# Two transformer blocks in float32: the high and low part of the activations in one matmul of the feed-forwards' first weights

**Profiler page.** The page is one execution under the profiler, slowest core; times in us unless marked ns, Lnnn a source line. Parts: engine busy times, 40 slices in busy tenths (PEclk is TensorE's granted clock), DMA queues, the critical chain, the costliest instruction groups (busy, mean ns, idle before and its releaser), DMA issues.

```text
span 3279.1 us, 54915 instructions
## 1 busy us (share of the span) xinstructions
PE 3103.6 (95%) x23323; PEld 2925.9 (89%) x23323; DVE 2129.8 (65%) x2566; ACT 1377.3 (42%) x1682; POOL 307.6 (9%) x255
## 2 busy tenths in 40 slices
PE   5799998998899999999998999999999999999998
PEld 1488778998889999999998999999998989899897
DVE  6689997777677555554687776666455745545455
ACT  2232223443344343434555564554434544434443
POOL 4545652000000000000000000000000100000000
PEclk8899999999999999999999999999999999999999
DMA  8855458868768666666555555545565556666664
GB/s 299 270 161 154 146 173 271 279 218 262 256 198 274 181 185 185 181 185 182 179 175 157 167 170 176 148 149 161 174 192 168 174 186 187 188 191 185 189 186 154
DMA packets 311506, 632.46 MB, mean 193 GB/s; under 512 B 30096, under 2 KB 34816, under 8 KB 310624
## 3 DMA queue, kind: packets, MB, share of 16 engines
q1 hardware_dynamic: 298496, 618.74, 60.5%
q10 hardware_dynamic: 11904, 5.61, 0.6%
q0 software_dynamic: 864, 4.60, 0.4%
HBM read 624.66 MB, written 4.21 MB: 192 GB/s over the span
## 4 chain that ended last, share of the span: by engine, by line
PE 69%; DVE 6%; DMA 6%; ACT 2%; issue 2%; ACTq 0%; DVEq 0%
PE PS L854 19%; PE PS L855 19%; PE PS L856 19%; PE PS L867 4%; PE PS L869 4%; PE PS L868 4%; DMA raw<-in_w_in 2%; DVE wlo L1650 2%; ACT whi L2157 2%; DVE aacc L1639 1%; DMA raw<-in_w_out 1%; DMA raw<-in_w_proj_attn 1%; DMA raw<-in_w_ff 1%; DMA raw<-in_w_proj_ssm 1%; DVE F L1394 1%
## 5 line engine op out<-in xcount | busy, mean ns | idle before, releaser
L854 PE MATMUL PS<-R,whi 128*128 128x256 f32 x6848 | 1972.5, 288 | 78.9 <-DVE wlo L1650 42.7
L855 PE MATMUL PS<-R,whi 128*128 128x256 f32 x6848 | 1951.5, 285 | 0.0
L856 PE MATMUL PS<-R,wlo 128*128 128x256 f32 x6848 | 1950.8, 285 | 0.0
L1650 DVE TENSOR_TENSOR wlo<-raw,whi 128x1024 fp32r<-128x1024 f32 x983 | 1239.6, 1266 | 968.7 <-ACT whi L2157 966.9
L2157 ACT ACTIVATE whi<-raw 128x1024 fp32r<-128x1024 f32 x983 | 1035.4, 1058 | 1406.7 <-PE PS L856 849.8
L854 PEld LDWEIGHTS PS<-R,whi 128*128 128x128 f32 x6848 | 1328.1, 194 | 123.2 <-issue 58.4
L855 PEld LDWEIGHTS PS<-R,whi 128*128 128x128 f32 x6848 | 1329.2, 194 | 1.2 <-issue 1.0
L856 PEld LDWEIGHTS PS<-R,wlo 128*128 128x128 f32 x6848 | 1328.2, 194 | 0.0
L867 PE MATMUL PS<-whi,R 128*128 128x512 f32 x512 | 199.7, 390 | 0.0
L869 PE MATMUL PS<-wlo,R 128*128 128x512 f32 x512 | 199.3, 389 | 0.0
L868 PE MATMUL PS<-whi,R 128*128 128x512 f32 x512 | 199.2, 389 | 0.0
(11 more groups left out here) (346 smaller groups left out, 1667.2 us busy)
## 6 DMA issues: line engine op xcount, KB each, us to landing
raw<-in_w_in SPq DMA_DIRECT2D x295, 512.0 KB, 3.8
raw<-in_w_ff SPq DMA_DIRECT2D x256, 512.0 KB, 4.5
raw<-in_w_ada SPq DMA_DIRECT2D x175, 512.0 KB, 5.0
raw<-in_w_mlp_up SPq DMA_DIRECT2D x128, 512.0 KB, 3.7
raw<-in_w_mlp_down SPq DMA_DIRECT2D x128, 512.0 KB, 4.8
raw<-in_w_out SPq DMA_DIRECT2D x64, 512.0 KB, 4.9
raw<-in_w_rnn_proj SPq DMA_DIRECT2D x32, 512.0 KB, 3.8
raw<-in_w_attn_proj SPq DMA_DIRECT2D x32, 512.0 KB, 4.7
```

Of the source, the lines that this page charges most:

```text
L854: pe.matmul(o, whi[:, s, c:c + P], x.operand.hi(k), start=first, stop=False, skip_group_check=True)
L855: pe.matmul(o, whi[:, s, c:c + P], x.operand.lo(k), start=False, stop=False, skip_group_check=True)
L856: t = pe.matmul(o, wlo[:, s, c:c + P], x.operand.hi(k), start=False, stop=end, skip_group_check=True)
L1650: v.tensor_tensor(wlo[:, i % SPN, :], words(j), whi[:, i % SPN, :].bitcast(F32), ALU.subtract).then_inc(lo_done, 1)
```

**Starting point.**

| | before |
|---|---|
| time, median of 3 runs | 3275.33 us (3267.19 to 3278.85) |
| profiled execution, its own time | 3280.39 us |
| profiled execution, span | 3279.1 us |
| TensorE matmul busy | 3103.6 us (95%), 23323 instructions |
| VectorE busy | 2129.8 us (65%) |
| ScalarE busy | 1377.3 us (42%) |
| granted TensorE clock, mean | 0.979 |
| moved by DMA | 632.46 MB, mean 193 GB/s |

**Computes.**

```python
# first block
h2 = rms_norm(x, norm_mlp_g[l]) * (1.0 + sc2) + sh2
x = x + g2 * (jnp.square(jax.nn.relu(h2 @ w_ff1[l])) @ w_ff2[l])
# second block
h = rmsnorm(x, norm_mlp_pre[l])
u = jnp.square(jax.nn.relu(h @ w_mlp_up[l]))
x = x + rmsnorm(u @ w_mlp_down[l], norm_mlp_post[l])
```

**Modification.** In the `ff1` panels (all but panels 1 and 3 of the 32, counted from 0), the two matmuls that share the high part of a weight tile become one of 512 columns, whose moving operand is the high part of the activations beside the low part. Its result fills a bank: one half holds the products with the high part, the other those with the low part. The product with the weights' low part is added to the first half. A panel so takes four banks in place of two, and the two halves are added when they are read out: ScalarE copies one out of PSUM, VectorE adds the other, then takes relu and square in one instruction. `ff1` panels alternate between banks 0 to 3 and 4 to 7, the second-weight panels go round four pairs of banks, and the token sums and the transposes of x in the second block (`stats4b`, `turn_x`, `turned_x`, `token_factors`) move from the first `ff1` panels of that block to a place behind its first round of `ff1` panels. (A hunk that only renames semaphores is left out.)

```diff
@@ -34,6 +34,8 @@
 NWIDE = 56
 SSM0 = 11
 STRIDE = 7
+
+ONE_SUM = (1, 3)
 MAGIC = 12582912.0
 TWO_PI = 2.0 * math.pi
 GELU_C = 0.7978845608028654
@@ -125,6 +127,11 @@
         o = self.blocks[k // 8] * 4096 + 2048 + (k % 8) * T
         return self.R[:, o:o + n * T]
 
+    def both(self, k):
+
+        o = self.blocks[k // 8] * 4096
+        return self.R[:, o:o + 4096].rearrange("p (h k n) -> p h k n", h=2, k=8)[:, :, k % 8, :]
+
 
 class Panel:
 
@@ -134,6 +141,9 @@
         self.operand, self.ready, self.freed = operand, ready, freed
 
         self.by_token = by_token
+
+        self.two_sums = name == "ff1" and i not in ONE_SUM
+        self.banks = 4 if self.two_sums else 2
         self.ids = list(range(first, first + units))
 
     @property
...
@@ -378,11 +388,15 @@
     for i in range(4):
         panel("w_out", i, w2("w_out"), 0, 16, i * 512, mg, lambda k: (mg_ready, k // 4 + 1), (evac_v["res1"], i + 1))
 
+    def hidden_freed(j):
+
+        return (evac_v["hid"], j + 1 - sum(i in ONE_SUM for i in range(j))) if j not in ONE_SUM else (evac_a["hid"], j + 1)
+
     def ffn(W1, W2, src, ready, hidden, c0, name2, freed2):
         for ch in range(4):
             for i in range(4):
                 j = c0 + 4 * ch + i
-                panel("ff1", j, W1, 0, 16, ch * 2048 + i * 512, src, ready, (evac_a["relu"], j + 1))
+                panel("ff1", j, W1, 0, 16, ch * 2048 + i * 512, src, ready, hidden_freed(j))
             for i in range(4):
                 panel(name2, 4 * ch + i, W2, ch * 16, 16, i * 512, hidden,
                       lambda k, j=c0 + 4 * ch: (hid_ready, j + k // 4 + 1), (freed2, 4 * ch + i + 1), name2 == "o")
@@ -414,7 +428,12 @@
     ends = {x.last: x for x in panels}
     place = {id(x): n for n, x in enumerate(panels)}
     for x in panels:
-        x.bank = 2 * (place[id(x)] % 2)
+        if x.name == "ff1":
+            x.bank = 4 * (x.i % 2)
+        elif x.name == "o" or x.name == "ff2" and x.i < 12:
+            x.bank = 2 * (x.i % 4)
+        else:
+            x.bank = 2 * (place[id(x)] % 2)
 
     def passed(name, i):
 
@@ -525,7 +544,7 @@
 
     def tensor_program():
 
-        free = {4: None, 5: None, 6: None, 7: None}
+        free = {b: (h_ready, 8) if b < 4 else None for b in range(8)}
 
         def wait_bank(b):
             if free[b] is not None:
@@ -815,8 +834,7 @@
                     t = pe.transpose(PS[:, bank, m * P:m * P + P], xr3[:, 4 * q + m, i * P:i * P + P], ident[:, :])
                 t.then_inc(f_turned, 1)
                 free[bank] = (f_copied, j + 1)
-                for e in range(4):
-                    yield
+                yield
 
         def main(n):
             if n < 0:
@@ -829,8 +847,12 @@
             x = panel_of[n]
             u = x.ids.index(n)
             if u == 0:
-                at = place[id(x)]
-                pe.wait_ge(*(panels[at - 2].freed if at >= 2 else (h_ready, 8)))
+                mine = range(x.bank, x.bank + x.banks)
+                for b in mine:
+                    if b == x.bank or free[b] != free[b - 1]:
+                        wait_bank(b)
+                for b in mine:
+                    free[b] = x.freed
             pe.wait_ge(lo_done, n + 1)
             s = n % SPN
             if x.by_token:
@@ -846,11 +868,16 @@
                 if x.ready(k) != asked:
                     asked = x.ready(k)
                     pe.wait_ge(*asked)
-                bank = x.bank + m // 2
-                o = PS[:, bank, (m % 2) * T:(m % 2) * T + T]
+                bank = x.bank + m * x.banks // 4
                 end = u == x.units - 1 and (c, k, m) == [t for t in todo if t[2] == m][-1]
                 first = u == 0 and bank not in begun
                 begun.add(bank)
+                if x.two_sums:
+                    pe.matmul(PS[:, bank, :].rearrange("p (h n) -> p h n", h=2), whi[:, s, c:c + P], x.operand.both(k),
+                              start=first, stop=end, skip_group_check=True)
+                    t = pe.matmul(PS[:, bank, 0:T], wlo[:, s, c:c + P], x.operand.hi(k), start=False, stop=end, skip_group_check=True)
+                    continue
+                o = PS[:, bank, (m % 2) * T:(m % 2) * T + T]
                 pe.matmul(o, whi[:, s, c:c + P], x.operand.hi(k), start=first, stop=False, skip_group_check=True)
                 pe.matmul(o, whi[:, s, c:c + P], x.operand.lo(k), start=False, stop=False, skip_group_check=True)
                 t = pe.matmul(o, wlo[:, s, c:c + P], x.operand.hi(k), start=False, stop=end, skip_group_check=True)
@@ -904,9 +931,9 @@
             new += [pair(pr) for pr in range(16) if n == PAIR_TICK[pr]]
             if n == end_of["wo2", 3]:
                 stats_by_tile("stat4", SQ_WO + 3, 4, a_once.at("std4"))
-            if n == end_of["wo2", 3] + 14:
+            if n == end_of["ff1", 19] + 2:
                 new.append(stats4b())
-            if n == end_of["wo2", 3] + 20:
+            if n == end_of["ff1", 19] + 6:
                 new.append(turn_x())
             return new
 
@@ -1298,8 +1325,11 @@
         def hidden(x, op):
             j = x.i
             r = ffr[:, j % 2, :]
-            v.wait_ge(evac_a["relu"], j + 1)
-            v.tensor_tensor(r, r, r, ALU.mult).then_inc(hid_sq, 1)
+            v.wait_ge(evac_a["hid"], j + 1)
+            if x.two_sums:
+                v.tensor_tensor(g3(r), PS[:, x.bank:x.bank + 4, 0:T], g3(r), ALU.add).then_inc(evac_v["hid"], 1)
+                v.wait_ge(*hidden_freed(j))
+            v.scalar_tensor_tensor(r, r, 0.0, r, ALU.max, ALU.mult).then_inc(hid_sq, 1)
             yield
             yield
             v.wait_ge(hid_hi, j + 1)
@@ -1589,7 +1619,8 @@
                 yield
                 yield
                 add_squares(p, SQ_X)
-            yield
+
+        def token_factors():
             yield
             v.wait_ge(*p_once.at("stat4b"))
             v.tensor_scalar(rs4, PS[:, 4, 0:2], 1.0 / D, 1e-6, ALU.mult, ALU.add).then_inc(v_own, 1)
@@ -1683,6 +1714,8 @@
                 new.append(residual_norm())
             if n == end_of["wo2", 3]:
                 new.append(norm4())
+            if n == end_of["ff1", 19] + 2:
+                new.append(token_factors())
             return new
 
         def evacuation(x):
@@ -1936,7 +1969,10 @@
             a.wait_ge(*passed("ff1", j))
             if j > 1:
                 a.wait_ge(hid_ready, j - 1)
-            a.activation(r, banks(x), ACT.Relu).then_inc(evac_a["relu"], 1)
+            if x.two_sums:
+                a.copy(r.rearrange("p (k n) -> p k n", k=4), PS[:, x.bank:x.bank + 4, T:2 * T]).then_inc(evac_a["hid"], 1)
+            else:
+                a.copy(r, banks(x)).then_inc(evac_a["hid"], 1)
             yield
             a.wait_ge(hid_sq, j + 1)
             ch = j % 16 // 4
```

More of the change, by code:

```diff
@@ L307, in program @@
     n1_scaled, n1_hi, h_ready = sem("n1_scaled"), sem("n1_hi"), sem("h_ready")
-    evac_a = {n: sem("a_" + n) for n in ("u", "ga", "gb", "q", "k", "v", "relu", "gr", "gt", "wo")}
-    evac_v = {n: sem("v_" + n) for n in ("ps", "pa", "res1", "res2", "conv", "rp", "ap", "o")}
+    evac_a = {n: sem("a_" + n) for n in ("u", "ga", "gb", "q", "k", "v", "hid", "gr", "gt", "wo")}
+    evac_v = {n: sem("v_" + n) for n in ("ps", "pa", "res1", "res2", "hid", "conv", "rp", "ap", "o")}
     e_done = sem("e_done")
```

**Predicted.** The prediction took TensorE's own stream as the limit in the feed-forward: 240 units saving 24 us, with part of 1.6 us perhaps given back, left about 23 us of gain, so 3252 us, range 3244 to 3261.

**Outcome.** New time over old: 0.9955, so close to no change.

The changed kernel takes 3262.8 us (median of 15 runs, 3258.44 to 3269.24) against 3278.85 us for the kernel before on the same chips. The ratio is 0.9955 with a 95% interval from 0.9947 to 0.9964. That is a gain of 14.8 us (3278.85 x 0.0045; the interval gives 11.8 to 17.4; the two medians lie 16.1 us apart), where 23 us were forecast.

What follows compares the result with a forecast made beforehand.

Steps and rivals of the forecast that it cites:

- TensorE bounds the stage: Feed-forward stages: TensorE never stops, busy 100.00 of 100 us, so the change is worth what its own stream loses.
- The saving in a pair, 12.5 ns: Changed `ff1` panels: two short matmuls cost 239.2 ns, one long 227; 240 units of 8 pairs save 24 us.
- The strongest way to a slower kernel: Joined stream: pieces 8 KB apart or two widths in turn cost 12 ns over two short matmuls; 3298 us, slower chance 0.04.
- the likeliest case: Whole kernel: about 23 us of gain, 0.7%, to 3252 us; chance 0.88 of faster by over 0.3%.
- Little lost elsewhere: Outside TensorE's saving: part of two early panels' 1.6 us may be given back; VectorE has room for its 1.2 us pass.
- The range: Whole kernel's time: 3244 to 3261 us around the predicted 3252 us.

Runs made afterwards that it cites:

- the two grouped kernels: Changed kernel with four joined matmuls, then four short, per k tile: 3259.13 us against 3280.69 before; or eight, then eight, per unit: 3252.96 beside 3275.17.

**Why the prediction was right in its direction and missed in size.**

The measured outcome is a gain of 14.8 us of 3278.85 (ratio 0.9955, 0.9947 to 0.9964). Its main cause: in 30 of the 32 panels of first weights two matmuls of 256 columns, which start 120 ns apart, became one of 512, and the pair of that one with the short matmul behind it takes 353.3 ns where three short ones took 360. It would have been 346.7 ns at the rate that each width has in a stream of its own; the rest is lost where two widths take turns. Four of the 30 panels alternate in the same way and yet took 346.6 ns for a pair, so taking turns costs in most panels, not in all, and what sets this is open.

**TensorE bounds the stage: right.** It was busy 100.00 of 100 us in the feed-forward before and after, and what its stream saved came out as time, but for the first two changed panels: 208 units of weights at 53 ns and 32 units at 107 ns make 14.5 us, of which those two panels gave 0.8 back.

**The saving in a pair, 12.5 ns: this step failed.** The prediction took the price of 512 columns, 227 ns, from the stage with the second weights of the second block, where every matmul has 512 columns, and carried it into a stream where long and short alternate. There the joined matmul and its short neighbour cost 6.7 ns more than their prices added up. The term was half its size: 1920 pairs at 12.5 ns are 24 us, at 6.7 ns 12.8. (The figure of 12.5 was itself a little off: 239.2 less 227 is 12.2, and the starts in the full streams, 120.0 and 226.7 ns apart, give 13.3.) That it is the alternation is shown by three runs. With all matmuls of the panels made 512 wide each took 226.7 ns again, with the same operand in two pieces and the same banks; that kernel took 3452.14 us (one execution, beside 3275.17). With the same matmuls ordered four long and four short in turn, the excess of a unit of weights over its full rate of 2.773 us fell from 53 to 33 ns, and with eight long and eight short to 22 ns; these two kernels took 3259.13 us (beside 3280.69 before on the same chip) and 3252.96 us (one execution, beside 3275.17). The excess is not a fixed sum for each change of width: going from eight changes each way in a unit to two and to one leaves more than a quarter and an eighth of it. It sits in the long matmuls that follow short ones: eight long ones in a row took 1.84 us, where 226.7 ns each make 1.81, and the eight short ones behind them 0.95, where 120 ns each make 0.96.

**The strongest way to a slower kernel: its second half was the right mechanism, far smaller.** The prediction named two things that might break the stream, the pieces 8 KB apart and two widths in turn, and gave them a price of 12 ns above the two short matmuls. The pieces cost nothing: with the operand read in one piece, in two or in four, three pairs took 1.06 us each time. The two widths in turn took back half of the saving in a pair. The sentence weighed this only as a disaster; the likeliest case left no room for a part of it.

**Little lost elsewhere: right, with one part larger than allowed for.** The prediction put 1.6 us on the two changed panels before and in the stretch where the modulation's weights still arrive, and allowed that part of it might be given back. All of it was: they saved 0.8 us, and when the next changed panel began, the kernel was as far ahead as at their start (2.31 and 2.32 us). The rest holds. TensorE never waited for an `ff1` panel's banks. VectorE's added pass took 1.225 us in each of 30 panels, and its busy share rose from 51.23 to 54.94 us of 100. In the stretch behind the second norm VectorE was busy 18.69 of 20 us and TensorE 20.00. The waits for the weights' low part changed from 42.7 to 45.0 us over the whole kernel.

**The range.** It reached from 3244 to 3261 us and the median was 3262.8. Part of that is the starting point: the kernel before measured 3275.33 us in 3 runs ahead of the prediction and 3278.85 in 15 runs with the result. The larger part is the 8 us between 23 and 14.8.

The Trainium skill, page "TensorE: Matmul & The Clock Gate", section "Back-to-back issue gap", gives the gap of an isolated matmul as the columns over 2.4 GHz plus 2.5 ns, which is 109.2 ns for 256 columns and 215.8 for 512, and about 131 ns for 512 columns in a sustained stream with a weight load before each matmul. By the first of these, as an estimate, joining two would save 2.5 ns, 4.8 us over 1920 pairs. This case's traces agree with neither: in full streams with one weight load for each matmul and float32 operands, they have 120 and 226.7 ns, 13.3 ns above the columns' time at 2.4 GHz in each, and the measurement decides.

**What to carry to other kernels.**

A price read from a stream of equal matmuls holds for a stream of equal matmuls. Before carrying it into a mixed one, look for a stretch that already mixes the widths, or leave room for half of the gain to go. If matmuls of two widths are needed, put those of one width together as far as banks and buffers allow: the same work took 2.827, 2.806 and 2.795 us for a unit with eight, two and one change each way.

**What the runs showed of the hardware.**

A wide matmul behind short ones starts slower than its full rate, and recovers. In the kernel with all matmuls of the panels 512 wide, `ff1` panel 4 begins behind a stream of short ones:

```profile
1126.29 0.40 PE L876 MATMUL PS<-R,whi 128*128 128x512 f32 x1
...
1127.45 0.39 PE L878 MATMUL PS<-R,wlo 128*128 128x512 f32 x1
...
1128.59 0.39 PE L876 MATMUL PS<-R,whi 128*128 128x512 f32 x1
```

The first five wide ones take 1.16 us, the next five 1.14, and further on in the panel each takes 226.7 ns.

At the lower level of the clock (1.2 GHz, granted clock 0.50), where TensorE starts the second block's `ff1` panels behind a wait of 7.37 us, joining saved nothing. Two rows of the kernel before, then two of the kernel after:

```profile
2542.17 0.41 PE L854 MATMUL PS<-R,whi 128*128 128x256 f32 x1
2544.09 0.41 PE L854 MATMUL PS<-R,whi 128*128 128x256 f32 x1
```

```profile
2531.59 0.63 PE L876 MATMUL PS<-R,whi 128*128 128x512 f32 x1
2533.51 0.63 PE L876 MATMUL PS<-R,whi 128*128 128x512 f32 x1
```

In both, 1.92 us for three groups: 0.64 us for three short matmuls as for a joined and a short one. The saving was there only at the full clock, at which almost all of the changed panels ran.

The alternating stream has two rhythms. In 26 of the 30 panels three pairs take 1.06 us; in `ff1` panels 8 to 11 of the first block a pair took 346.6 ns throughout, at the same granted clock of 1.00 and with the same instructions. It was this same round in the kernels with one piece and with four. What differs is how the stream before it ran. The timeline of the kernel after, where the second weights end and panel 8 begins:

```profile
1298.32 0.29 PE L881 MATMUL PS<-R,whi 128*128 128x256 f32 x1
1298.45 0.28 PE L882 MATMUL PS<-R,whi 128*128 128x256 f32 x1
1298.56 0.28 PE L883 MATMUL PS<-R,wlo 128*128 128x256 f32 x1
...
1299.05 0.40 PE L876 MATMUL PS<-R,whi 128*128 128x512 f32 x1
...
1299.75 0.39 PE L876 MATMUL PS<-R,whi 128*128 128x512 f32 x1
```

and where panel 12 begins, one round later:

```profile
1479.47 0.28 PE L883 MATMUL PS<-R,wlo 128*128 128x256 f32 x1
1479.59 0.28 PE L881 MATMUL PS<-R,whi 128*128 128x256 f32 x1
1479.71 0.28 PE L882 MATMUL PS<-R,whi 128*128 128x256 f32 x1
...
1479.95 0.40 PE L876 MATMUL PS<-R,whi 128*128 128x512 f32 x1
...
1481.01 0.40 PE L876 MATMUL PS<-R,whi 128*128 128x512 f32 x1
```

In the first entry the short matmuls start at uneven distances, 0.13 and 0.11 us, and the joined stream behind them is the fast one; in the second they are even at 0.12, and three pairs take 1.06 us. The mean distance of the short ones is 0.12 in both. In the kernels with one and with four pieces the short ones ahead of this round are uneven in the same way, and in the two grouped kernels, where they are even, the round is as long as the others. So a stream of matmuls seems to hand a phase (how its starts are spaced) on to the next, and the excess seems to depend on it. That is a reading of the entries, not a tested cause: what sets the phase, and whether a kernel could hold the fast one, stays open.
